# Two alternating SBUF homes for the left column half of the expert weights, read by TensorE through a register

## The chip, the cores and the metric

The kernel runs on one core of one Trainium2 chip. The metric is the device time of one execution in microseconds (us); lower is better. Everything is float32.

## What is computed

One layer of a hybrid encoder step on 336 tokens (64 sample tokens, 16 meta tokens, 256 prompt tokens) of width 1024: an mLSTM branch and a latent-attention branch, merged by gates, then a mixture of 32 experts with the top 4 chosen per token, then a last RMSNorm. The part that matters here is the mixture:

```python
def expert_block(args):
    xb, e = args
    gu = xb @ w_gu[e] + b_gu[e]                       # (block, 1024) @ (1024, 2048)
    gate = jnp.minimum(gu[:, :D_FF], SWIGLU_LIMIT)
    up = jnp.clip(gu[:, D_FF:], -SWIGLU_LIMIT, SWIGLU_LIMIT)
    hid = (up + 1.0) * gate * jax.nn.sigmoid(SWIGLU_ALPHA * gate)
    return hid @ w_dn[e] + b_dn[e]                    # (block, 1024) @ (1024, 1024)
```

Tokens are sorted by expert and cut into blocks that belong to one expert each. Each expert has 8 MB of gate and up weights and 4 MB of down weights, 12 MB in all; 32 experts make 384 MB that must come from HBM once.

## The kernel before

The kernel is written engine by engine with semaphores; nothing is scheduled by a tool. Until about 590 us it does the mixing branches, the output projection and the router, with its weights in panels of a tile called `ring`. From there on it runs the experts in blocks of 64 tokens (`BLK`). How many blocks an expert has is computed on the chip (`nbi` holds the number of all blocks, `bei[b]` the expert of block b, `firsti[e]` the number of the last block before expert e), so the loops of the expert stage run over register values.

The `ring` holds exactly one expert: twelve pieces of 1 MB (128 partitions by 2048 values). Eight are gate/up pieces, one for each 128 rows of the contraction (`up_w(k)`, k = 0 to 7), four are down pieces (`dn_w(j)`, j = 0 to 3). Each piece has its own semaphore (`up_in[k]`, `dn_in[j]`).

SyncE (SP) issues all weight loads in program order on one queue. Its loop over experts (L566 to L575) waits, piece by piece, until the last block of the expert before has read that piece (`m_up` counts gate/up steps of TensorE, eight to a block; `m_down` counts down steps, four to a block), and then loads the same piece of the next expert into the same place.

TensorE (PE) runs over blocks (loop at L1099). I call the four matmuls of one `gate_up(k)` or one `down(j)` a unit; the profile shows 8 matmul records for a unit, since a float32 matmul makes two. The two halves of the output columns go to the two halves of the PE array's columns. The work of neighbouring blocks is interleaved. One pass for block b is:

```python
tokens_turned(); bias(b + 1); hidden_turned(b)
gate_up(0, e1)
down(0, e); down(1, e); down(2, e)
gate_up(1, e1)
down(3, e)
for k in range(2, 8):
    gate_up(k, e1)
```

where `e` is the expert of block b and `e1` that of block b + 1. So the first gate/up unit of a block is run before the down units of the block before it. `gate_up(k)` (L1040, its last step L1046) waits for its own piece, `down(j)` (L1066) for its own. ScalarE (ACT), VectorE (DVE) and GpSimd (POOL) do the sigmoid, the clamps and products, the gather of the tokens' rows and the store of the results beside it. After the last block SP loads the results back (`y_turn`, L586) and DVE adds them and normalises.

Of the kernel before, what the change touches and what calls it, by code (L numbers as in the profile page):

```python
# [22 lines left out]
D = 1024  # L23
# [68 lines left out]
UPSLOT, DNSLOT = [4, 5, 3, 0], [1, 2]  # L92
# [104 lines left out]
def build(nc, i, o, x_rows_dram, y_rows_dram):  # L197
    with ExitStack() as ctx:
# [7 lines left out]
        ring = sb("ring", [128, 6 * SLOT])  # L206
        r_xt = sb("r_xt", [128, KD * NT])
        r_o = sb("r_o", [128, KD * NT])
        r_kv = sb("r_kv", [128, 3968])
        r_qk = sb("r_qk", [128, 16 * (NT + 3)])  # L210
        r_v = sb("r_v", [128, KD * NT])
# [3 lines left out]
        vec_rows = sb("vec_rows", [128, 128])  # L215
        conv_rows = sb("conv_rows", [48, 128])
# [3 lines left out]
        u_pad = sb("u_pad", [128, 2, NT + 6])  # L220
        sig = sb("sig", [128, 2, NT + 3])
# [10 lines left out]
        wrow = sb("wrow", [4, 2, NT])  # L232
        emat = sb("emat", [128, 2, NT])
        wib_hi = sb("wib_hi", [128, 2, NT])
# [14 lines left out]
        bd_rows = r_v[0:NE, 0:1024]  # L249
# [50 lines left out]
        g_ffn_b = r_v[:, 1216:2240]  # L300
        g_fin_b = r_xt[:, 0:1024]
        w_rt = r3(r_xt[:, 1024:1280], KD)
# [38 lines left out]
        inslot = r3(r_kv[:, 0:12 * BLK], 12)  # L341
        inblk = r3(r_kv[:, 1536:1536 + 12 * NB1], 12)
        spread = r3(r_o[:, 384:384 + 12 * NB1], 12)
        prod = r_o[:, 0:384].rearrange("p (t k e) -> p t k e", t=3, k=4)
        cmp6 = r_v[:, 2240:2240 + NE * 6].rearrange("p (e n) -> p e n", n=6)

        xg = r3(r_kv[:, 0:512], 8)
        hidT = r3(r_kv[:, 512:1024], 4)
        gt = r_kv[:, 1024:1536]
        up = r_kv[:, 2048:2560]  # L350
        sg = r_o[:, 0:512]
        gateT = r_o[0:NE, 2048:2048 + NT]
        hid = r_v[:, 0:512]
        xrow = r_v[0:BLK, 1216:2240]
        yrow = r_xt[:, 1280:1792]

        def up_w(k):
            at = UPSLOT[k // 2] * SLOT + 2 * D * (k % 2)
            return ring[:, at:at + 2 * D]
# [5 lines left out]

        def dn_w(j):
            at = DNSLOT[j // 2] * SLOT + 2 * D * (j % 2)
            return ring[:, at:at + 2 * D].rearrange("p (s f) -> p s f", s=2)
# [27 lines left out]
        up_in = [sem(f"up_in{n}") for n in range(8)]  # L396
        dn_in = [sem(f"dn_in{n}") for n in range(4)]
# [68 lines left out]
        gu = i["w_gate_up"][0].rearrange("e (k p) f -> p e k f", p=128)  # L466
        dn = i["w_down"][0].rearrange("e (j p s) f -> p e j (s f)", p=128, s=2)
# [5 lines left out]
        def _(sp):  # L473
# [73 lines left out]
            for k in range(4):  # L547
                sp.dma_start(up_w(k), gu[:, 0, k, :]).then_inc(up_in[k], 16)
# [6 lines left out]
            sp.dma_start(w_rt, i["w_router"][0].rearrange("(k p) e -> p k e", p=128)).then_inc(ld_late, 16)  # L555
            sp.dma_start(g_fin_b, i["g_final_norm"].rearrange("(a d) -> a d", a=1).broadcast_to([128, D])
                         ).then_inc(ld_late, 16)
            filled(sp, "ya", 7)
            for k in range(4, 8):
                sp.dma_start(up_w(k), gu[:, 0, k, :]).then_inc(up_in[k], 16)  # L560
            filled(sp, "out", 2, 0)
            filled(sp, "out", 2, 1)
            for j in range(4):
                sp.dma_start(dn_w(j).rearrange("p s f -> p (s f)"), dn[:, 0, j, :]).then_inc(dn_in[j], 16)
            sp.wait_ge(moe_tab, 1)
            with sp.Fori(1, NE) as e:  # L566
                before = sp.value_load(firsti[0:1, bass.ds(e, 1)].bitcast(I32), min_val=0, max_val=MAXB)  # L567
                for k in range(8):
                    sp.wait_ge(m_up, before * 8 + k + 1)
                    sp.dma_start(up_w(k), gu[:, bass.ds(e, 1), k, :].rearrange("p a f -> p (a f)")  # L570
                                 ).then_inc(up_in[k], 16)
                for j in range(4):
# [28 lines left out]
        def _(pe):  # L601
# [432 lines left out]
            def gate_up(k, e):  # L1034

                pe.wait_ge(up_in[k], 16 * e + 16)
                w = up_w(k)
                if k < 7:
                    for q in range(4):
                        ins = pe.matmul(half(gate_bank if q < 2 else up_bank, q % 2), xg[:, k, :],  # L1040
                                        w[:, 512 * q:512 * q + 512], start=False, stop=False, skip_group_check=True)
                    ins.then_inc(m_up, 1)
                    return
                for bank_, q0, done in ((gate_bank, 0, m_gate), (up_bank, 2, m_up)):
                    for t in range(2):
                        ins = pe.matmul(half(bank_, t), xg[:, 7, :], w[:, 512 * (q0 + t):512 * (q0 + t) + 512],  # L1046
                                        start=False, stop=True, skip_group_check=True)
# [77 lines left out]
            for j in range(4):  # L1125
                down(j, NE - 1)
# [966 lines left out]
```

## Time and profile before

| | us |
|---|---|
| three timed runs | 1670.5, 1674.56, 1681.05 (median 1674.56) |
| span of the profiled execution, first to last instruction | 1674.4 |
| TensorE busy in it | 1529.6 (91%) |
| mean DMA rate over the span | 286 GB/s |
| DMA rate in slices 17 to 19 of 40, inside the expert stage | 416, 419, 407 GB/s |

For the profiled execution only its span is given; it lies 0.2 us below the median of the timed runs. TensorE's busy time counts overlapping matmuls once. In the list of 40 slices of the span, the expert stage begins in slice 15.

### The profile page before, as it was taken

How to read it: one execution, taken by the hardware profiler on the slowest of the kernel's cores; microseconds unless marked ns; L12 is line 12 of the kernel's file. 1: busy time of each engine (PE TensorE's matmuls, PEld its weight loads, DVE VectorE, ACT ScalarE, POOL GpSimd, SP SyncE). 2: the span in 40 equal slices, each digit the busy share in tenths (PEclk: the TensorE clock that was granted, in tenths of full speed). 3: DMA queues.
4: the chain of work that ended last, by engine and by line, in shares of the span. 5: the costliest groups of instructions: out<-in, count | busy, mean ns of one | idle time of the engine just before them, and what ended most of it. 6: DMA issues, size and time to landing. Idle time of an engine off the chain costs nothing.

```text
span 1674.4 us, 20671 instructions
## 1 busy us (share of the span) xinstructions
PE 1529.6 (91%) x7178; PEld 703.5 (42%) x7179; DVE 354.8 (21%) x859; ACT 348.2 (21%) x672; POOL 125.6 (8%) x232
## 2 busy tenths in 40 slices
PE   8999999999999998887899988788999887998994
PEld 6676666666665433222233332222333222332331
DVE  2655422334211521010011010100111010101015
ACT  3535423534100211111111111101111110111111
POOL 0200000000000010000001000000101000010010
PEclk9999999999999999898999999889999997999996
DMA  7221232212464379999989899999899999579897
GB/s 262 92 79 57 95 109 78 76 51 101 139 237 166 134 288 409 416 419 407 417 311 415 353 415 417 412 411 421 312 368 393 412 414 402 215 309 411 324 409 265
DMA packets 92698, 478.17 MB, mean 286 GB/s; under 512 B 13096, under 2 KB 17053, under 8 KB 43507
## 3 DMA queue, kind: packets, MB, share of 16 engines
q1 hardware_dynamic: 84168, 461.47, 69.7%
q0 software_dynamic: 8096, 16.04, 2.9%
q8 instruction: 23, 0.38, 0.1%
q10 hardware_dynamic: 394, 0.15, 0.0%
q14 instruction: 17, 0.13, 0.0%
HBM read 472.06 MB, written 15.51 MB: 291 GB/s over the span
## 4 chain that ended last, share of the span: by engine, by line
PE 73%; DMA 18%; DVE 4%; issue 3%; SPq 1%; ACT 1%; ACTq 0%; DVEq 0%; POOLq 0%; POOL 0%
PE bank L613 28%; PE bank L1040 21%; DMA ring<-in_w_gate_up 17%; PE bank L1066 17%; PE bank L617 3%; PE bank L1046 1%; DVE r_kv L1494 1%; DVE r_v L1497 1%; PE bank L889 1%; DVE r_c L1497 1%; SPq L567 0%; PE bank L764 0%; DVE r_qk L1491 0%; SPq L574 0%; PE bank L884 0%
## 5 line engine op out<-in xcount | busy, mean ns | idle before, releaser
L1040 PE MATMUL bank<-ring,r_kv 128*64 128x512 f32 x2184 | 519.6, 623 | 89.7 <-DMA ring<-in_w_gate_up 89.0
L1040 PEld LDWEIGHTS bank<-ring,r_kv 128*64 128x64 f32 x2184 | 156.6, 142 | 397.7 <-issue 302.1
L1066 PE MATMUL bank<-ring,r_kv 128*64 128x512 f32 x1248 | 292.2, 612 | 0.7 <-ACT r_kv L1150 0.7
L613 PE MATMUL bank<-r_xt,ring 128*128 128x336 f32 x848 | 249.1, 448 | 1.1 <-ACT r_o L1150 0.9
L1491 DVE TENSOR_SCALAR r_kv<-bank 128x512 f32<-128x512 f32 (+1 forms) x80 | 55.0, 687 | 919.4 <-PE bank L1046 917.9
L613 PEld LDWEIGHTS bank<-r_xt,ring 128*128 128x128 f32 x848 | 158.1, 190 | 78.0 <-issue 5.6
L1066 PEld LDWEIGHTS bank<-ring,r_kv 128*64 128x64 f32 x1248 | 93.3, 144 | 198.2 <-issue 197.3
L1150 ACT ACTIVATE r_xt<-bank 128x512 f32<-128x512 f32 x39 | 23.3, 597 | 511.8 <-PE bank L1066 511.8
L1437 ACT ACTIVATE r_o<-r_kv 128x512 f32<-128x512 f32 x39 | 24.6, 631 | 318.2 <-DVE r_kv L1491 318.2
L617 PEld LDWEIGHTS bank<-const,r_v 64*128 64x128 f32 (+3 forms) x524 | 50.0, 157 | 77.2 <-DVE r_v L1497 43.9
L617 PE MATMUL bank<-const,r_v 64*128 64x64 f32 (+3 forms) x524 | 64.4, 259 | 10.6 <-DVE r_v L1497 10.4
L1046 PE MATMUL bank<-ring,r_kv 128*64 128x512 f32 x312 | 73.5, 592 | 0.0
L613 PE MATMUL bank<-ring 128*128 128x336 f32 (+2 forms) x288 | 69.1, 428 | 0.0
L1150 ACT ACTIVATE r_kv<-bank 128x512 f32<-128x512 f32 (+3 forms) x85 | 49.8, 586 | 91.5 <-PE bank L617 86.2
L613 PE MATMUL bank<-ring,r_kv 128*128 128x128 f32 (+4 forms) x192 | 59.2, 445 | 1.2 <-DVE r_kv L1494 1.2
L613 PEld LDWEIGHTS bank<-ring 128*128 128x128 f32 (+2 forms) x288 | 44.9, 188 | 20.8 <-issue 2.8
L1437 ACT ACT_TABLE_LOAD x39 | 50.0, 1283 | 12.8 <-ACT r_xt L1150 12.6
L1030 PE MATMUL bank<-bgu,r_qk 32*64 32x512 f32 x312 | 42.4, 612 | 9.1 <-DVE r_kv L1491 8.8
L2049 POOL COPY r_qk<-r_qk 128x1 uint32 x39 | 7.3, 186 | 559.2 <-ACT r_xt L1150 559.2
L2025 POOL DMA_INDIRECT r_v<-x_rows,r_qk x41 | 39.7, 968 | 47.1 <-POOL r_qk L2042 33.2
L2053 POOL DMA_INDIRECT y_rows<-r_xt,r_qk x39 | 40.4, 1037 | 34.4 <-POOL r_qk L2049 34.4
L613 PEld LDWEIGHTS bank<-ring,r_kv 128*128 128x128 f32 (+3 forms) x192 | 30.3, 182 | 28.8 <-issue 23.2
(257 smaller groups left out, 958.2 us busy)
## 6 DMA issues: line engine op xcount, KB each, us to landing
ring<-in_w_gate_up SPq DMA_DIRECT2D x256, 1024.0 KB, 16.4
ring<-in_w_down SPq DMA_DIRECT2D x128, 1024.0 KB, 14.6
ring<-in_w_in SPq DMA_DIRECT2D x12, 2048.0 KB, 8.0
ring<-in_w_proj_b SPq DMA_DIRECT2D x2, 2048.0 KB, 7.8
ring<-in_w_proj_a SPq DMA_DIRECT2D x2, 2048.0 KB, 9.7
ring<-in_w_out SPq DMA_DIRECT2D x2, 2048.0 KB, 8.0
ring<-y_rows SPq DMA_DIRECT2D x8, 512.0 KB, 9.1
ring<-in_w_uq SPq DMA_DIRECT2D x2, 1152.0 KB, 9.2
```

The source lines that it names most:

```text
L613: ins = pe.matmul(out, l, r, start=(n == 0), stop=(n == len(pairs) - 1), **kw)
L617: return pe.transpose(out, src, ident[0:src.shape[0], 0:src.shape[0]])
L1030: pe.matmul(half(gate_bank if q < 2 else up_bank, q % 2), pick[32 * q:32 * q + 32, :], bgu[32 * q:32 * q + 32, :], start=True, stop=False, ...
L1040: ins = pe.matmul(half(gate_bank if q < 2 else up_bank, q % 2), xg[:, k, :], w[:, 512 * q:512 * q + 512], start=False, stop=False, skip_gr ...
L1046: ins = pe.matmul(half(bank_, t), xg[:, 7, :], w[:, 512 * (q0 + t):512 * (q0 + t) + 512], start=False, stop=True, skip_group_check=True)
L1066: ins = pe.matmul(half(out_bank, t), hidT[:, 2 * (j % 2) + s, BLK * h:BLK * h + BLK], w[:, s, 512 * t:512 * t + 512], start=(j == 0 and s ...
L1150: return act.activation(out, src, ACT.Copy, scale=scale)
L1437: act.activation(sg, gt, ACT.Sigmoid, scale=ALPHA).then_inc(m_sig, 1)
L1491: return dve.tensor_scalar(out, a, s1, s2, op0, op1)
L1497: return dve.scalar_tensor_tensor(out=out, in0=a, scalar=s, in1=b, op0=op0, op1=op1)
L2025: pool.indirect_dma_start(xrow, None, x_rows_dram[:, :], bass.IndirectOffsetOnAxis(ap=column[0:BLK, :].bitcast(U32), axis=0), bounds_check ...
L2053: pool.indirect_dma_start(y_rows_dram[:, :], bass.IndirectOffsetOnAxis(ap=now[:, 1:2].bitcast(U32), axis=0), yrow, None, bounds_check=8 * ...
```

## The change

- The weights of an expert lie in HBM as one array `experts`, made on the host before the launch: half (0 left, 1 right), expert, piece 0 to 5, 128 partitions, 2048 values. Pieces are still 1 MB, and there are still twelve to an expert, six to a half. A piece 0 to 3 of one half holds two contraction steps (k = 2n and 2n + 1) for the 512 left (or right) columns of gate and of up; pieces 4 and 5 hold the down weights of j = 0, 1 and of j = 2, 3 for 512 output columns.
- `ring` grows from 24576 to 36864 values per partition: one home for the right half (`right`), two for the left half (`left[0]` for even experts, `left[1]` for odd ones). Tiles that are dead by the time of the experts (`r_xt`, `r_v`, `r_o`, `r_kv`) lie in the space of `left[1]`; small tiles of the expert stage move to other places.
- TensorE takes the left half from `own` or `own1`, a slice of `ring` at an offset kept in a register (even or odd expert); the right half has a fixed address. One unit waits for its left and its right piece together, and only every second unit has a wait.
- SP loads expert 0 and the left half of expert 1 before the loop, then goes through right(1), left(2), right(2), left(3), and so on, each of six pieces. A right piece waits for its last reader in the expert before (`m_up`, `m_down`); a left piece waits only for the landing of the same piece of the expert before.

```diff
+HALF = 6 * 2048
+EVEN, ODD = 3 * SLOT, 6 * SLOT
...
-        ring = sb("ring", [128, 6 * SLOT])
...
+        ring = sb("ring", [128, 9 * SLOT])
...
+        left = [ring[:, EVEN:EVEN + HALF], ring[:, ODD:ODD + HALF]]
+        right = ring[:, 0:HALF]
+
+        def piece(half, n):
+
+            return half[:, 2048 * n:2048 * n + 2048]
...
+            filled(sp, "ya", 7)
+            for n in range(2):
+                left_first(0, n)
+                right_first(n)
+            for n in range(2):
+                left_first(1, n)
+            filled(sp, "out", 2, 0)
+            for n in (2, 3):
+                right_first(n)
+            filled(sp, "out", 2, 1)
+            for n in (4, 5):
+                right_first(n)
+            for n in (4, 5):
+                left_first(1, n)
+            filled(sp, "lg", 2)
+            for n in (2, 3):
+                left_first(1, n)
...
-            with sp.Fori(1, NE) as e:
-                before = sp.value_load(firsti[0:1, bass.ds(e, 1)].bitcast(I32), min_val=0, max_val=MAXB)
-                for k in range(8):
-                    sp.wait_ge(m_up, before * 8 + k + 1)
-                    sp.dma_start(up_w(k), gu[:, bass.ds(e, 1), k, :].rearrange("p a f -> p (a f)")
-                                 ).then_inc(up_in[k], 16)
-                for j in range(4):
-                    sp.wait_ge(m_down, before * 4 + j + 1)
-                    sp.dma_start(dn_w(j).rearrange("p s f -> p (s f)"),
-                                 dn[:, bass.ds(e, 1), j, :].rearrange("p a f -> p (a f)")).then_inc(dn_in[j], 16)
+
+            def left_next(e, half):
+                for n in range(6):
+                    sp.wait_ge(left_in[n], 16 * e)
+                    sp.dma_start(piece(half, n), ex[0, n, :, bass.ds(e, 1), :].rearrange("p a f -> p (a f)")
+                                 ).then_inc(left_in[n], 16)
+
+            def right_next(e, before):
+                for n in range(6):
+                    if n < 4:
+                        sp.wait_ge(m_up, before * 8 + 2 * n + 2)
+                    else:
+                        sp.wait_ge(m_down, before * 4 + 2 * n - 6)
+                    sp.dma_start(piece(right, n), ex[1, n, :, bass.ds(e, 1), :].rearrange("p a f -> p (a f)")
+                                 ).then_inc(right_in[n], 16)
+
+            with sp.Fori(0, NE // 2 - 1) as pair:
+                odd = sp.snap(2 * pair + 1)
+                even = sp.snap(2 * pair + 2)
+                right_next(odd, sp.value_load(firsti[0:1, bass.ds(odd, 1)].bitcast(I32), min_val=0, max_val=MAXB))
+                left_next(even, left[0])
+                right_next(even, sp.value_load(firsti[0:1, bass.ds(even, 1)].bitcast(I32), min_val=0, max_val=MAXB))
+                left_next(sp.snap(2 * pair + 3), left[1])
+            right_next(NE - 1, sp.value_load(firsti[0:1, NE - 1:NE].bitcast(I32), min_val=0, max_val=MAXB))
...
+            def halves_in(n, e):
+
+                pe.wait_ge(left_in[n], 16 * e + 16)
+                pe.wait_ge(right_in[n], 16 * e + 16)
+
+            def gate_up(k, e, own):
+
+                if k % 2 == 0:
+                    halves_in(k // 2, e)
+                for bank_, q, done in ((gate_bank, 0, m_gate), (up_bank, 1, m_up)):
+                    at = 1024 * k + 512 * q
+                    for t, w in ((0, own), (1, right)):
+                        ins = pe.matmul(half(bank_, t), xg[:, k, :], w[:, at:at + 512], start=False, stop=(k == 7),
+                                        skip_group_check=True)
+                    if k == 7 or q == 1:
+                        ins.then_inc(done, 1)
...
+            def down(j, e, own):
+
+                if j % 2 == 0:
+                    halves_in(4 + j // 2, e)
...
+                own = ring[:, bass.ds(pe.snap(e % 2 * (ODD - EVEN) + EVEN), HALF)]
+                own1 = ring[:, bass.ds(pe.snap(e1 % 2 * (ODD - EVEN) + EVEN), HALF)]
```

SP's loop before, at the border between gate/up and down pieces of one expert (an ISA row is a register operation, which may carry a wait):

```order
L569 REGISTER_ALU
L570 ISA [waits m_up]
L570 DMA ring<-in_w_gate_up 128x2048
L573 ISA
L574 ISA [waits m_down]
L574 DMA ring<-in_w_down 128x2048
```

SP's loop now, at the end of a right half and the begin of the left half that follows:

```order
L599 ISA
L600 ISA [waits m_down]
L600 DMA ring<-in_experts 128x2048
L599 REGISTER_ALU
L600 ISA [waits m_down]
L600 DMA ring<-in_experts 128x2048
L590 ISA
L591 ISA [waits left_in0]
L591 DMA ring<-in_experts 128x2048
L591 ISA [waits left_in1]
```

Before, the last down piece of an expert is followed by its successor's gate/up piece 0; now, the last right piece is followed by the six left pieces of the next expert, and only then comes right piece 0.

PE's loop before, from `gate_up(0)` on:

```order
L1036 ISA [waits m_xg]
L1040 MATMUL bank<-ring,r_kv 64x512 [waits up_in0]
L1040 MATMUL bank<-ring,r_kv 64x512 x3
L1061 ISA [waits yrow_free,m_hidT]
L1066 MATMUL bank<-ring,r_kv 64x512 [waits dn_in0]
L1066 MATMUL bank<-ring,r_kv 64x512 x3
```

PE's loop now, at the same place:

```order
L1071 ISA [waits m_xg]
L1081 ISA [waits right_in0,left_in0]
L1081 MATMUL bank<-ring,r_qk 64x512 x2
L1081 ISA
L1081 MATMUL bank<-ring,r_qk 64x512 x2
L1071 ISA [waits yrow_free,m_hidT]
L1102 ISA [waits right_in4,left_in4]
L1102 MATMUL bank<-ring,r_qk 64x512 x2
```

A register operation stands ahead of every second matmul, 24 of them in a pass, and the waits for weights stand on such operations and no longer on matmuls.

## Rows read from the trace of the kernel before

**Rows 1.** The page: the span, and the group of the down matmuls

```profile
span 1674.4 us, 20671 instructions
...
L1066 PE MATMUL bank<-ring,r_kv 128*64 128x512 f32 x1248 | 292.2, 612 | 0.7 <-ACT r_kv L1150 0.7
```

**Rows 2.** Stretches (us, busy by engine, PE clock, DMA share, GB/s)

```profile
537.00:566.00 29.00, 29.00 (x93) 13.50 (x92) 7.08 (x18) 6.07 (x11) 1.10 (x2) 1.00 0.09 36
566.00:590.00 24.00, 20.24 (x146) 12.00 (x144) 17.27 (x58) 4.41 (x12) 1.56 (x2) 0.93 0.49 194
651.00:830.00 179.00, 144.95 (x666) 48.67 (x664) 17.01 (x30) 20.36 (x28) 14.49 (x23) 0.89 1.01 414
978.00:1155.00 177.00, 143.90 (x658) 48.28 (x656) 17.00 (x30) 20.86 (x29) 15.26 (x23) 0.88 1.01 415
1306.00:1424.00 118.00, 94.34 (x428) 31.66 (x426) 11.34 (x20) 13.03 (x19) 9.90 (x15) 0.87 1.01 410
1424.00:1527.00 103.00, 101.14 (x504) 35.18 (x502) 11.34 (x20) 16.71 (x22) 10.83 (x18) 1.00 0.72 288
1527.00:1550.00 23.00, 16.89 (x76) 5.68 (x74) 2.83 (x5) 1.83 (x3) 2.04 (x3) 0.85 1.01 422
```

**Rows 3.** Waits: us in total, times, longest

```profile
PE bank L1040 <- DMA ring<-in_w_gate_up: 89.0, 17, 7.1
```

**Rows 4.** Timeline of SP, expert stage: start us, us, what, times

```profile
617.86 7.20 SPq L574 DMA_DIRECT2D ring<-in_w_down  x4
...
827.44 7.20 SPq L574 DMA_DIRECT2D ring<-in_w_down  x4
...
874.81 7.20 SPq L574 DMA_DIRECT2D ring<-in_w_down  x4
883.28 9.02 SPq L570 DMA_DIRECT2D ring<-in_w_gate_up  x8
898.50 7.20 SPq L574 DMA_DIRECT2D ring<-in_w_down  x4
...
1093.04 7.20 SPq L574 DMA_DIRECT2D ring<-in_w_down  x4
...
1123.92 7.20 SPq L574 DMA_DIRECT2D ring<-in_w_down  x4
...
1423.27 7.20 SPq L574 DMA_DIRECT2D ring<-in_w_down  x4
...
1494.33 7.20 SPq L574 DMA_DIRECT2D ring<-in_w_down  x4
...
1549.94 7.20 SPq L574 DMA_DIRECT2D ring<-in_w_down  x4
...
1597.31 7.20 SPq L574 DMA_DIRECT2D ring<-in_w_down  x4
...
1620.99 7.20 SPq L574 DMA_DIRECT2D ring<-in_w_down  x4
```

**Rows 5.** Timeline of PE, a pass without a wait for weights

```profile
891.73 0.71 PE L617 MATMUL bank<-const,r_v 64*128 64x64 f32 x8
892.66 1.09 PE L1030 MATMUL bank<-bgu,r_qk 32*64 32x512 f32 x8 [0.23 <-DVE r_kv L1491]
...
894.66 1.94 PE L1040 MATMUL bank<-ring,r_kv 128*64 128x512 f32 x8
...
903.30 1.89 PE L1066 MATMUL bank<-ring,r_kv 128*64 128x512 f32 x8
```

**Rows 6.** Timeline of PE, a pass with such a wait

```profile
759.25 3.68 PE L1040 MATMUL bank<-ring,r_kv 128*64 128x512 f32 x8 [5.13 <-DMA ring<-in_w_gate_up]
...
770.05 1.88 PE L1066 MATMUL bank<-ring,r_kv 128*64 128x512 f32 x8
```

**Rows 7.** Line L570 in 1468 to 1470 us, one load onto idle DMA

```profile
L570 SPq DMA_DIRECT2D ring<-in_w_gate_up x1: 336/336/336, 1468.9 to 1468.9; - x1
...
DMA to landing us min/median/max: 4.9/4.9/4.9
```

**Rows 8.** A register operation of PE's sequencer: times, ns min/median/max

```profile
L1061 PEldq FUSED_REGOPS  x38: 37/37/37, 614.8 to 1617.9; - x38
```

More of the change, by code:

```diff
@@ L546, in _, with left_first, right_first @@
             sp.dma_start(bd_rows, i["b_down"][0]).then_inc(ld_late, 16)
-            for k in range(4):
-                sp.dma_start(up_w(k), gu[:, 0, k, :]).then_inc(up_in[k], 16)
+            def left_first(e, n):
+                sp.dma_start(piece(left[e % 2], n), ex[0, n, :, e, :]).then_inc(left_in[n], 16)
+            def right_first(n):
+                sp.dma_start(piece(right, n), ex[1, n, :, 0, :]).then_inc(right_in[n], 16)
+            for n in range(2, 6):
+                left_first(0, n)
             filled(sp, "g", 3)
@@ L1032, in bias @@
                               start=True, stop=False, skip_group_check=True)
[L1034 to L1047, printed above, removed]
-                    ins.then_inc(done, 1)
+            def halves_in(n, e):
[11 more added lines that the diff above has]
+                        ins.then_inc(done, 1)
             def hidden_turned(b):
@@ L1055, in hidden_turned @@
                         at = 128 * (2 * j + s)
-                        ins = turn(ht_bank[:, at:at + 128], hid[:, 256 * j + s:256 * j + 256:2])
+                        ins = turn(ht_bank[:, at:at + 128], hid[:, at:at + 128])
                 ins.then_inc(m_turn, 1)
-            def down(j, e):
-                pe.wait_ge(dn_in[j], 16 * e + 16)
-                w = dn_w(j)
-                h = j // 2
+            def down(j, e, own):
+                if j % 2 == 0:
+                    halves_in(4 + j // 2, e)
                 for s in range(2):
-                    for t in range(2):
-                        ins = pe.matmul(half(out_bank, t), hidT[:, 2 * (j % 2) + s, BLK * h:BLK * h + BLK],
-                                        w[:, s, 512 * t:512 * t + 512], start=(j == 0 and s == 0),
-                                        stop=(j == 3 and s == 1), skip_group_check=True)
+                    at = 8192 + 512 * (2 * j + s)
+                    for t, w in ((0, own), (1, right)):
+                        ins = pe.matmul(half(out_bank, t), hidT[:, 2 * (j % 2) + s, BLK * (j // 2):BLK * (j // 2) + BLK],
+                                        w[:, at:at + 512], start=(j == 0 and s == 0), stop=(j == 3 and s == 1),
+                                        skip_group_check=True)
                 ins.then_inc(m_down, 1)
@@ L1095, in _ @@
                         down_bias(banks[n], n // 2, n % 2).then_inc(bd_full, 1)
-                gate_up(k, 0)
+                gate_up(k, 0, left[0])
             pe.wait_ge(bd_free, 6)
@@ L1108, in _ @@
                 pe.wait_ge(m_xg, b + 2)
-                gate_up(0, e1)
+                gate_up(0, e1, own1)
                 pe.wait_ge(m_hidT, b + 1)
                 pe.wait_ge(yrow_free, b + 1)
-                down(0, e)
-                down(1, e)
-                down(2, e)
-                gate_up(1, e1)
-                down(3, e)
+                down(0, e, own)
+                down(1, e, own)
+                down(2, e, own)
+                gate_up(1, e1, own1)
+                down(3, e, own)
                 for k in range(2, 8):
-                    gate_up(k, e1)
+                    gate_up(k, e1, own1)
             pe.wait_ge(m_xrow, 16 * nb + 16)
@@ L1125, in _ @@
             for j in range(4):
-                down(j, NE - 1)
+                down(j, NE - 1, left[1])
         @block.scalar
```

105 lines of the change are left out of this document (51 added, 54 removed).

## The prediction

> **What bounds the kernel now.** I read the page first, then the stretches, the waits of PE, SP's timeline, and single passes of PE's loop. The page gives a span of 1674.4 us, and 1248 records for the down matmuls: 32 of them (4 units of 8) make a block, so there are 39 blocks on 32 experts, seven more than experts [rows 1]. The stretches show two regimes in the expert stage. From 651 to 830 us DMA is fully busy at 414 GB/s while PE works 145 of 179 us. From 1424 to 1527 us PE works 101 of 103 us while DMA has a share of 0.72 [rows 2]. So neither is the bound all the time: DMA needs about 31 us for an expert, PE 23.7 us for a block, and an expert with two blocks lets DMA rest because the one home is full. The sum of this is 89.0 us in 17 waits of PE for weights [rows 3].
>
> SP's timeline gives the map. SP issues the down pieces of expert e when `down(0)` of the last block of expert e - 1 is done, so the starts of these groups lie one expert apart. In a DMA-bound stretch that is 1123.92 - 1093.04 = 30.88 us, or 2.57 us for each of twelve pieces. Where DMA is ahead it is 898.50 - 874.81 = 23.69 us. Five gaps of 47.4 us are experts with two blocks (the first from 827.44 to 874.81, the last from 1549.94 to 1597.31), and one gap of 71.1 us (1423.27 to 1494.33) is an expert with three [rows 4]. That accounts for the seven extra blocks. From the first group (617.86) to the last (1620.99) are 1003.1 us and 37 passes: 20 at 23.69 and 17 at 31.1 [rows 4].
>
> **The order of the loads is the main term.** The change gives the left half a second home, but SP still issues everything on one queue in program order. After right piece 5 of expert e, which waits for `down(3)` of the last block of e - 1, come the six left pieces of e + 1, and only behind them right piece 0 of e + 1. PE needs this last one for `gate_up(0)` of e + 1. In PE's order `gate_up(0)` of the next block stands ahead of all down units of the present one, so `down(3)` of expert e, which frees right piece 5 of e + 1, comes after it. This closes a ring: `down(3)` of e - 1, eight pieces through the queue, `gate_up(0)` of e + 1, six units to `down(3)` of e. For an expert with one block its length is:
>
> - from the end of `down(3)` to the issue: 903.30 + 1.89 = 905.19 [rows 5], and the last of SP's four issues begins at 898.50 + 7.20 - 0.33 = 905.37 [rows 4, 7]; 0.2 us;
> - the first piece onto idle DMA: 4.9 us from issue to landing [rows 7];
> - seven more pieces at 2.57 us: 18.0 us [rows 4]. SP issues eight loads in 9.02 us [rows 4], so it is not what they wait for;
> - from the start of `gate_up(0)` after such a stall to the end of `down(3)`: 770.05 + 1.88 - 759.25 = 12.7 us [rows 6]. Without a stall it is 903.30 + 1.89 - 894.66 = 10.5 us [rows 5]; the first unit after the stall takes 3.68 us instead of 1.94, and the granted clock of that stretch is 0.89 against 1.00 in one without such waits [rows 2].
>
> Together 35.8 us. Before, an expert with one block cost 23.7 us or, behind DMA, 30.9 us; the ring is longer than both, so no lead that DMA may have gained can shorten it. DMA is then not full: right pieces 4 and 5 are asked for only in the middle of the ring, and the queue runs empty ahead of them.
>
> Which changes of expert pay it? There are 31. The first is free, since left(1) is loaded ahead and right(1) follows block 0 piece by piece. The change out of an expert with more than one block is free: its successor's left half comes in during the first block, and the right pieces then find the queue empty. That is six. The other 24 pay. With 24 passes at 35.8 and 13 at 23.69 the stage from 617.86 to the last group takes 859.2 + 308.0 = 1167.2 us instead of 1003.1: +164 us. Parts ahead of 617.86 and behind 1620.99 are kept (below).
>
> The Trainium skill, page "DMA: Bandwidth & Descriptors", section "Queues, rings and completion order", says that each DMA engine takes descriptors in ring order, but that completions are not FIFO across engines. By the first half the sum above stands; by the second, right piece 0 could land well ahead of its place, and the sum would go to that of the second rival below. The wait rows fit the first half.
>
> **Bounds of the ring.** Low: pieces at 1.049 MB / 414 GB/s = 2.53 us [rows 2], no slow clock (10.5 us): 0.2 + 4.9 + 17.7 + 10.5 = 33.3 us, or +104 us in all. High: 0.6 us more for the landing, 2.61 us a piece, 13.2 us in PE for a longer slow stretch: 37.2 us, or +198 us. These last three are estimates, made by widening the rows above by a few per cent. I take the middle term, since it is measured in passes of this loop.
>
> **The register reads.** PE gets 24 register operations in a pass. The nearest row is of its own: 37 ns for one of them [rows 8]. So they make 0.9 us of the sequencer's time, in a pass of 23.7 us. At a loop border the sequencer of before goes through two register loads and several such operations, and the first transpose still starts without an idle time [rows 5], so it runs ahead of the array by more than that. I take 0. No row shows a matmul with a register address; from above, each operation could stop the array like the one that waits for DVE ahead of the bias, 0.23 us [rows 5], which makes the third rival. If the cover of the queue is gone after a stall, 12 operations of 37 ns lie in the ring: 0.4 us a ring, inside the range. A gain from below is excluded, since the number and shape of the matmuls are the same.
>
> **The coarser waits.** One wait now stands for two units and two pieces. Behind a stalled `gate_up(0)` on PE are the five down and gate units that free the right pieces, and the stores; that is in the ring already. Later units do not wait: right pieces 1 to 3 land 2.6 us apart, and PE needs piece 1 only 12.7 us after piece 0.
>
> **The early loads.** 18 pieces instead of 12 come ahead of the loop. Six more are 15.4 us of DMA. In 537 to 566 us the DMA share is 0.09 and in 566 to 590 us 0.49 [rows 2], so they fit in; the first gather of tokens may come 0 to 3 us later. I take 0. The moved small tiles change no instruction that is on the way; one buffer less, one wait more for the last gain vector, which is loaded a thousand us before its use.
>
> **Sum.** 1674.4 + 164 = 1838 us of span; since the span lies 0.2 us below the median of the runs shown, the same number is my time. Own range 1778 to 1872.
>
> **The rivals.** First, the intended effect: DMA gets up to six pieces ahead, 15.4 us, at every rest. The Trainium skill, "Trainium Kernel Development and Optimization", section "Best Practices", advises double-buffering to overlap DMA with compute, which points this way. In the four stretches where DMA is full, PE idles 34, 33, 24 and 6 us [rows 2]; three of them would lose 15.4 us each and the last all of its 6 and 2 of slow clock: -54 us, 1620 us. For it speaks that DMA rests between them (share 0.72 [rows 2]). Against it: it needs right piece 0 to arrive without the six left pieces ahead of it. It decides as soon as the ring is shorter than 23.7 us, so if `gate_up(0)` were served within 11 us of `down(3)`.
>
> Second, the order costs nothing but the lead: the queue never empties and each of the 24 changes takes the 30.9 us of twelve pieces: 24 x 30.88 + 308.0 - 1003.1 = +46 us, 1720 us. Against it: right pieces 4 and 5 cannot be issued before `down(1)` and `down(3)`.
>
> Third, register operations stop the array: 12 x 0.23 = 2.8 us more in each ring and 24 x 0.23 = 5.5 us in each free pass, 24 x 2.8 + 13 x 5.5 = 139 us on top, 1977 us. Against it speaks the gapless loop border [rows 5].
>
> **Chances.** Forecast 0.85; first rival 0.05; second 0.04; third 0.04; something between, such as a faster first landing, 0.02. A measurement of this kernel tells about 1% from no change, 17 us. Faster by over 1% is the first rival, 0.05. Within 1% would take a mixture that I see no mechanism for, 0.03. Slower 0.92. The range leaves out most of the rivals: 1785 to 1872.
>
> **What would show it.** Right: some 24 waits of PE for `in_experts` of about 35.8 - 23.7 - 2.2 = 10 us each, 240 us in all, at `gate_up(0)`; SP's groups of right piece 4 and 5 some 36 us apart; a DMA rate near 12.6 MB / 35.8 us = 350 GB/s in the stretch that was full at 414, with PE's clock below 1.00. Wrong: waits of 5 us or fewer with DMA full (second rival), no waits behind the first rest (first), or gaps inside runs of matmuls with no wait for weights (third).

## The result, and the profile after

The changed kernel takes 1869.11 us (median of four runs, 1865.72 to 1870.8) against 1673.19 us for the kernel before beside it: a ratio of 1.1162, 95% interval [1.1131, 1.1193]. The forecast was 1838 us, range 1785 to 1872. Direction, place and size are as forecast; the point lies 31 us too low, and the time stands 3 us below the upper end of the range.

Page of the changed kernel, against 1674.4 us in [rows 1]:

```profile
span 1863.9 us, 21605 instructions
```

Its waits (us in total, times, longest), the answer to [rows 3]:

```profile
PE bank L1081 <- DMA ring<-in_experts: 262.4, 24, 11.9
```

There are 24 waits, all at line L1081, which is `gate_up`, and none at the down units. Their mean is 10.9 us; before there were 17 of 5.2 us.

Timeline of SP in the changed kernel, the answer to [rows 4]. L600 issues right pieces, L591 left pieces:

```profile
658.93 3.09 SPq L591 DMA_DIRECT2D ring<-in_experts  x6
663.56 32.27 SPq L600 DMA_DIRECT2D ring<-in_experts  x6
696.11 3.10 SPq L591 DMA_DIRECT2D ring<-in_experts  x6
700.13 32.80 SPq L600 DMA_DIRECT2D ring<-in_experts  x6
```

The six left pieces go out in one burst of 3.1 us. The six right pieces before them are spread over 32 us, since each waits for its reader. One left group begins 696.11 - 658.93 = 37.2 us after the other. Between the first left group of the loop (at 623.22) and the last (at 1783.41) there are 29 gaps: five of 47.2 us (experts of two blocks), one of 70.8 (three blocks), and 23 rings of 35.7 to 38.1 us, 37.1 in the mean. The 24th ring ends with the last expert, behind which no left group follows.

One ring in the timeline of PE (L1081 is a gate/up unit, L1102 a down unit):

```profile
656.26 1.88 PE L1102 MATMUL bank<-ring,r_qk 128*64 x8
657.98 10.47 PE L1081 MATMUL bank<-ring,r_qk 128*64 x48
...
682.79 3.68 PE L1081 MATMUL bank<-ring,r_qk 128*64 x8 [11.50 <-DMA ring<-in_experts]
686.25 5.63 PE L1102 MATMUL bank<-ring,r_qk 128*64 x24
691.71 1.89 PE L1081 MATMUL bank<-ring,r_qk 128*64 x8
693.43 1.89 PE L1102 MATMUL bank<-ring,r_qk 128*64 x8
```

`down(3)` ends at 656.26 + 1.88 = 658.14 us. The six gate units behind it still run; then PE waits 11.5 us for right piece 0. `gate_up(0)` starts at 682.79, and the next `down(3)` ends at 695.32: 37.18 us for the ring.

The landings of the first and the last of the ring's eight pieces:

```profile
L600 SPq DMA_DIRECT2D ring<-in_experts x1: 333/333/333, 658.3 to 658.3; - x1
...
DMA to landing us min/median/max: 5.2/5.2/5.2
...
L600 SPq DMA_DIRECT2D ring<-in_experts x1: 347/347/347, 663.6 to 663.6; - x1
...
DMA to landing us min/median/max: 18.9/18.9/18.9
```

Right piece 5 lands 5.2 us after its issue, right piece 0 only 18.9 us after its own, at 682.5: it stood behind the six left pieces. In this ring the pieces land in the order of issue, 2.4 to 3.8 us apart. The Trainium skill, "DMA: Bandwidth & Descriptors", section "Queues, rings and completion order", was weighed for this: ring order holds here, and the freedom of completions that it also names did not let right piece 0 pass the others.

Stretches of the changed kernel, the answer to [rows 2]:

```profile
651.00:830.00 179.00, 122.86 (x566) 41.15 (x562) 14.17 (x25) 18.53 (x25) 12.84 (x20) 0.83 0.87 342
667.00:670.00 3.00, 2.77 (x24) 1.06 (x20) 2.25 (x5) 1.23 (x2) 0.39 (x1) 1.00 1.01 427
670.00:673.00 3.00, 1.06 (x8) 0.42 (x4) 0.58 (x1) 0.60 (x1) 0.96 (x1) 1.00 1.02 431
673.00:676.00 3.00, 0.00 (x0) 0.00 (x0) 0.00 (x0) 0.00 (x0) 0.00 (x0) 0.54 1.05 392
676.00:679.00 3.00, 0.00 (x0) 0.00 (x0) 0.00 (x0) 0.00 (x0) 0.00 (x0) 0.50 0.99 348
```

Where DMA was full at 414 GB/s it now moves 342, and PE works 123 instead of 145 of 179 us. Neither engine is full: each waits for the other in turn. While PE waits, its granted clock falls to 0.50, the lower of its two levels (1.2 GHz), and the first unit after the wait takes 3.68 instead of 1.94 us.

GpSimd's timeline in the same ring, the store of the result rows and the gather of token rows:

```profile
660.11 1.03 POOL L2092 DMA_INDIRECT y_rows<-r_c,r_qk  x1 [0.89 <-POOL r_qk L2088]
...
670.68 0.96 POOL L2064 DMA_INDIRECT usig<-x_rows,r_qk  x1 [0.85 <-POOL r_qk L2081]
```

The gather is issued at 670.68, and from 673 to 679 us the rate falls from 431 to 392 and 348 GB/s while DMA stays busy. The gather comes 11.7 us after the first left piece of each ring, so this falls in the middle of the ring's eight pieces every time.

The register operations of PE's sequencer, the answer to [rows 8]:

```profile
L1081 PEldq FUSED_REGOPS  x608: 46/46/127, 611.5 to 1823.1; - x152
...
L1102 PEldq FUSED_REGOPS  x304: 46/46/102, 612.9 to 1812.8; - x152
```

There are 912 of them, 24 in each of 38 passes, of 46 ns.

### The profile page after: what moved, and what is told of

The parts are those of the page before. It is cut to its first block, busy times and chain, and to the rows that moved or that the text cites. A ratio compares the mean times of both kernels' runs of the same rounds, so it can differ in the third digit from the quotient of the medians.

```text
span 1863.9 us, 21605 instructions
## 1 busy us (share of the span) xinstructions
PE 1544.6 (83%) x7178; PEld 704.3 (38%) x7179; DVE 355.3 (19%) x859; ACT 347.9 (19%) x672; POOL 126.1 (7%) x232
## 4 chain that ended last, share of the span: by engine, by line
PE 64%; DMA 25%; SPq 4%; issue 3%; DVE 3%; ACT 1%; ACTq 0%; DVEq 0%; POOL 0%; POOLq 0%
PE bank L648 25%; DMA ring<-in_experts 24%; PE bank L1081 19%; PE bank L1102 15%; SPq L591 3%; PE bank L652 2%; DVE r_qk L1535 1%; DVE r_qk L1532 1%; PE bank L924 1%; SPq L600 1%; DVE r_c L1535 1%; PE bank L799 0%; SPq L608 0%; DMA ring<-y_rows 0%; DVE r_qk L1529 0%
## 5 line engine op out<-in xcount | busy, mean ns | idle before, releaser
L1081 PE MATMUL bank<-ring,r_qk 128*64 (+1 forms) x2496 | 599.1, 630 | 263.1 <-DMA ring<-in_experts 262.4
L648 PE MATMUL bank<-ring 128*128 128x336 f32 (+11 forms) x1648 | 450.1, 432 | 2.4 <-DVE ring L1532 1.2
L1081 PEld LDWEIGHTS bank<-ring,r_qk 128*64 128x64 f32 x2496 | 182.1, 143 | 621.5 <-issue 620.6
L648 PEld LDWEIGHTS bank<-ring 128*128 128x128 f32 (+3 forms) x1648 | 285.4, 187 | 153.6 <-issue 40.5
L1102 PE MATMUL bank<-ring,r_qk 128*64 (+1 forms) x1248 | 299.1, 623 | 0.7 <-ACT r_qk L1188 0.7
L1529 DVE TENSOR_SCALAR r_qk<-bank 128x512 f32<-128x512 f32 (+1 forms) x79 | 54.1, 685 | 1110.7 <-PE bank L1081 1110.4
L1102 PEld LDWEIGHTS bank<-ring,r_qk 128*64 128x64 f32 x1248 | 96.5, 148 | 207.4 <-issue 206.5
L1188 ACT ACTIVATE r_c<-bank 128x512 f32<-128x512 f32 (+6 forms) x74 | 35.4, 478 | 711.3 <-PE bank L1102 704.7
L1188 ACT ACTIVATE r_qk<-bank 128x512 f32<-128x512 f32 x79 | 47.2, 597 | 83.9 <-PE bank L652 78.8
L1188 ACT ACTIVATE ring<-bank 128x336 f32<-128x336 f32 (+13 forms) x121 | 44.2, 366 | 86.3 <-PE bank L652 40.5
L1475 ACT ACT_TABLE_LOAD x39 | 50.0, 1283 | 12.7 <-ACT r_c L1188 12.7
L2092 POOL DMA_INDIRECT y_rows<-r_c,r_qk x39 | 40.6, 1040 | 34.4 <-POOL r_qk L2088 34.4
L2064 POOL DMA_INDIRECT usig<-x_rows,r_qk x41 | 39.6, 966 | 47.4 <-POOL r_qk L2081 33.2
L652 PE MATMUL bank<-const,r_qk 128*128 128x128 f32 (+3 forms) x207 | 32.4, 284 | 10.9 <-DVE r_qk L1535 10.4
L652 PEld LDWEIGHTS bank<-const,r_qk 128*128 128x128 f32 (+3 forms) x207 | 21.2, 132 | 47.2 <-DVE r_qk L1535 43.9
```

The costliest lines, as they stand in the source:

```text
L648: ins = pe.matmul(out, l, r, start=(n == 0), stop=(n == len(pairs) - 1), **kw)
L652: return pe.transpose(out, src, ident[0:src.shape[0], 0:src.shape[0]])
L1081: ins = pe.matmul(half(bank_, t), xg[:, k, :], w[:, at:at + 512], start=False, stop=(k == 7), skip_group_check=True)
L1102: ins = pe.matmul(half(out_bank, t), hidT[:, 2 * (j % 2) + s, BLK * (j // 2):BLK * (j // 2) + BLK], w[:, at:at + 512], start=(j == 0 and s ...
L1188: return act.activation(out, src, ACT.Copy, scale=scale)
L1475: act.activation(sg, gt, ACT.Sigmoid, scale=ALPHA).then_inc(m_sig, 1)
```

## The experiments

My theory: the order of the loads closes a ring through SP's queue, and that ring is the whole loss. The rivals: the loss lies in the layout, in the coarser waits or in the register reads; or two homes give nothing whatever the order. All kernels compute the full result.

**The order undone, both homes kept (e_inter).**

```diff
-right_next(odd, sp.value_load(firsti[0:1, bass.ds(odd, 1)].bitcast(I32), min_val=0, max_val=MAXB))
-left_next(even, left[0])
+for n in range(6):
+    right_one(odd, before, n)
+    left_one(even, left[0], n)
```

The edit is shortened here: in the kernel the loop stands in a helper for odd and even experts.

> Two homes, register reads, waits and layout as in the changed kernel; only SP's order differs: each right piece of expert e is followed at once by the same left piece of e + 1, so no more than eleven pieces with free homes lie between right piece 0 and the next right piece 0, and none of them waits for down(3) right ahead of gate_up(0). Theory (the ring in the order of the loads): the 24 waits of 10.9 us go, DMA is full again in the stretches, PE waits for weights some 90 to 110 us in all as before the change, 1675 to 1700 us. No gain over the kernel before, since the single right half still lets DMA get no further ahead in the order in which PE needs the pieces. First rival of the prediction (two homes give the lead as soon as the order is right): about 1620 us. Rival layout or register reads (halves of 1 MB pieces, smaller registers' path): stays above 1800 us.

Measured: 1680.51 us, ratio to before 1.0032 [1.0016, 1.0047]. Its waits and its first full stretch:

```profile
PE bank L1086 <- DMA ring<-in_experts: 102.6, 17, 7.7
```

```profile
651.00:830.00 179.00, 141.68 (x656) 47.93 (x654) 17.00 (x30) 20.36 (x28) 14.45 (x23) 0.88 1.01 414
```

The 24 waits are 17 again and DMA is full at 414 GB/s, as before the change. Two homes, register addresses, halves and coarse waits are all still there; so the order alone makes 189 of the 196 us. No gain over the kernel before appears, as the theory said.

**The ring shortened (e_four, e_two).** Some of the left pieces go out behind right piece 3, the rest behind right piece 5.

```diff
-right_next(odd, sp.value_load(firsti[0:1, bass.ds(odd, 1)].bitcast(I32), min_val=0, max_val=MAXB))
-left_next(even, left[0])
+for n in range(6):
+    right_one(odd, before, n)
+    for q in [(), (), (), (0, 1), (), (2, 3, 4, 5)][n]:     # e_four
+    for q in [(), (), (), (0, 1, 2, 3), (), (4, 5)][n]:     # e_two
+        left_one(even, left[0], q)
```

The edit is shortened as above; each kernel has one of the two inner loops.

> As the changed kernel, but left pieces 0 and 1 of the next expert are issued behind right piece 3, and only left pieces 2 to 5 behind right piece 5: six instead of eight pieces in the ring. Theory (ring): each of the 24 rings is two pieces, 5.2 us, shorter, 37.3 to about 32.1 us, so 1869 - 24 x 5.2 = about 1744 us; waits of PE for in_experts fall from 10.9 to about 5.7 us. Second rival (12 pieces a change of expert whatever the order): the same time as the changed kernel, 1869, or 1720 if the order costs only the lead. Third rival (register operations): no change.

> As the changed kernel, but left pieces 0 to 3 of the next expert behind right piece 3 and only 4 and 5 behind right piece 5: four pieces in the ring. Theory (ring): a ring of 37.3 - 4 x 2.6 = 26.9 us is shorter than the 30.9 us that DMA needs for an expert, so the ring no longer decides and the time comes down to the DMA bound, 1680 to 1700 us, not to the 1620 us that a further 5.2 us less per change of expert would give. Second rival (only the number of pieces matters): no step from e_four.

Measured: e_four 1745.63 us, 1.0420 [1.0384, 1.0456], 2 us from the forecast; e_two 1712.82 us, 1.0225 [1.0205, 1.0244], 13 us above the forecast's upper end. SP's timeline in e_four (L598 right, L590 left):

```profile
658.60 2.15 SPq L590 DMA_DIRECT2D ring<-in_experts  x4
662.25 6.46 SPq L598 DMA_DIRECT2D ring<-in_experts  x4
668.99 0.85 SPq L590 DMA_DIRECT2D ring<-in_experts  x2
684.85 5.48 SPq L598 DMA_DIRECT2D ring<-in_experts  x2
690.52 2.50 SPq L590 DMA_DIRECT2D ring<-in_experts  x4
```

The groups of four are 690.52 - 658.60 = 31.9 us apart, which is also the mean of the 23 rings: the ring lost its two pieces, 5.2 us. In e_two the ring no longer decides, but the waits show why it does not come down to the time before:

```profile
PE bank L1086 <- DMA ring<-in_experts: 115.6, 24, 8.1
```

```profile
651.00:830.00 179.00, 147.18 (x674) 49.52 (x672) 17.01 (x30) 22.24 (x30) 15.41 (x24) 0.89 1.01 414
```

DMA is full, yet 24 changes of expert still wait, 4.8 us each, not 17. Its rings are 30.6 us apart in the mean. This is the second rival of the prediction, by which the order costs nothing but the lead: all 24 changes at the pace of DMA, 30.9 us for twelve pieces, worked out there as 1720 us. My expectation for e_two had left that out.

**The gather out of the ring (e_gather).** The forecast's ring was 1.4 us too short. GpSimd's gather for the coming block is held back until the first down unit of the present one.

```diff
 pool.wait_ge(idx_now, 2 * b + 1)
 pool.sem_inc(pool_goes, 1)
+pool.wait_ge(m_down, 4 * b + 1)
+pool.sem_inc(pool_goes, 1)
 rows_in(now[:, 0:1])
```

> As the changed kernel, but GpSimd's gather of the token rows for the block after next waits for the first down unit of the current one (m_down), which moves it out of the time in which the eight pieces of the ring load. Theory (the ring came out 1.5 us longer than forecast since gather and store of rows fall beside its eight pieces in every pass): each of 24 rings gets about 1 to 1.3 us shorter, 1869 - 24 to 31 = 1838 to 1845 us, and the steps between landings of the ring's pieces come back to 2.5 us. Rival (the step of 2.7 us is the price of this layout or of the queue): unchanged within 5 us.

Measured: 1837.71 us, 1.0967 [1.0935, 1.0998], 31 us below the changed kernel. Its waits:

```profile
PE bank L1081 <- DMA ring<-in_experts: 241.5, 24, 10.6
```

The mean wait is 10.1 us instead of 10.9, and the mean gap between left groups (23 rings) falls from 37.1 to 35.9 us; 24 times 1.2 us is 28 of the 31 us. The two stretches in which the changed kernel's rate fell to 392 and 348 GB/s:

```profile
673.00:676.00 3.00, 0.00 (x0) 0.00 (x0) 0.00 (x0) 0.17 (x1) 0.00 (x0) 0.77 0.99 421
676.00:679.00 3.00, 0.00 (x0) 0.00 (x0) 0.00 (x0) 0.00 (x0) 0.00 (x0) 0.50 1.02 429
```

Here they are the middle of a ring as well, and the rate stays. The gather is now issued at 690.10 us, where DMA has work to do for only part of the time (a share of 0.30 from 688 to 691 us). The forecast's ring of 35.8 us is that of a kernel whose gather lies elsewhere.

**One home (e_one) and one home read through a register (e_onereg).**

```diff
-own = ring[:, bass.ds(pe.snap(e % 2 * (ODD - EVEN) + EVEN), HALF)]
-own1 = ring[:, bass.ds(pe.snap(e1 % 2 * (ODD - EVEN) + EVEN), HALF)]
+own = own1 = left[0]                                                       # e_one
+zero = pe.value_load(bei[0:1, 0:1].bitcast(I32), min_val=0, max_val=1)     # e_onereg
+own = own1 = ring[:, bass.ds(pe.snap(zero * (ODD - EVEN) + EVEN), HALF)]   # e_onereg
```

In both, SP loads left and right piece n of the next expert on the same wait, one behind the other.

> The new layout in HBM (halves, pieces of two units), the coarser waits and the moved tiles, but one home for the left half at a fixed address, and left and right piece of a pair loaded one behind the other on the same wait, as in the kernel before. Theory (order alone costs): 1675 to 1700 us; the coarser waits cost at most the landing of one piece more (2.6 us) at each of some 17 waits, +0 to 44 us. Rival (layout or coarser waits carry a good part of the loss): 1720 us or more.

> As e_one (one left home, pairs loaded on the same wait), but TensorE takes the left half at an address that it computes into a register, always the same place: the price of the register reads alone. Theory (the register operations run ahead of the array and cost nothing): 1697 us as e_one, within 5 us. Third rival (each register operation stops the array 0.23 us): 24 x 0.23 = 5.5 us in each pass that does not wait for DMA, at least 13 of them, so 1768 us or more.

Measured: e_one 1696.79 us, 1.0124 [1.0094, 1.0153]; e_onereg 1697.22 us, 1.0129 [1.0108, 1.0150]. The register reads cost 0.4 us, which is nothing that can be measured: the two intervals leave room for some 6 us either way, and the third rival wanted 71 us or more. What e_one lost against the kernel before stands in its waits:

```profile
PE bank L1061 <- DMA ring<-in_experts: 109.6, 24, 8.5
```

```profile
651.00:830.00 179.00, 143.61 (x652) 51.88 (x650) 17.01 (x30) 20.36 (x28) 14.15 (x22) 0.88 1.01 415
```

The waits are 20.6 us more than the 89.0 of [rows 3], and the time is 21 us more; DMA is full at 415 GB/s, so the new layout does not slow the transfers. I put the price on the coarser waits, which show where no ring hides them: `gate_up(0)` now wants two pieces, and both are asked for only after `gate_up(1)` of the block before. No run takes the coarser waits out alone.

**What two homes are worth (e_lead, e_lead2).** In the order of e_inter a lead in left pieces is lost again, since every one is loaded behind its right piece. So SP here looks at the block counts and takes an order to suit: after an expert of several blocks the next left half goes first, while the right half is still read, and then three left pieces of the expert after it; otherwise left and right in pairs, without the pieces that are there already. `rests` and `rested` are the block counts of the last expert and of the one before it, the last number says how many left pieces are there already.

```diff
+with sp.If(rests < 2):
+    with sp.If(rested < 2):
+        pairs(e, before, par, 0)
+    with sp.Else():
+        pairs(e, before, par, 3)
+with sp.Else():
+    with sp.If(rested < 2):
+        ahead(e, e1, before, par, 0)
+    with sp.Else():
+        ahead(e, e1, before, par, 3)
```

> Two homes and register reads as in the changed kernel, but SP looks at the number of blocks of the last two experts and takes one of four orders: after an expert of one block left and right pieces in pairs, in the order of need; after an expert of several blocks all left pieces of the next expert ahead, while the right half is still read, and then left pieces 0 to 2 of the one after it between the right pieces. Theory (a second home is worth something only where an order in the queue lets it run ahead at a rest without closing a ring): the three long stretches in which DMA is full each begin with three to six pieces fewer to load, 7.7 to 15.4 us; I take three: 3 x 7.7 = 23 us under the kernel before, about 1652 us, range 1630 to 1675. First rival of the prediction in full: 1620 us. Rival (SP's branches or the single right half give it all back): 1680 us as e_inter or more.

Measured: 1688.80 us, 1.0082 [1.0064, 1.0099]; a miss, slower than e_inter. SP's timeline in e_lead (L598 right, L590 left):

```profile
731.70 0.33 SPq L590 DMA_DIRECT2D ring<-in_experts  x1
736.34 0.33 SPq L598 DMA_DIRECT2D ring<-in_experts  x1
741.97 0.34 SPq L590 DMA_DIRECT2D ring<-in_experts  x1
```

At 736.34 the last right piece of an expert goes out. The next issue is left piece 0 of the following expert, whose home has been free since the pass before, and which still goes out only 5.6 us later. At the borders before and after it is 9.8 and 10.0 us, and behind an expert of several blocks up to 12.2 us. What stands between them are SP's branches and, at every second border, the jump back to the start of its loop. In two stretches of 30 us DMA runs short:

```profile
690.00:720.00 30.00, 25.42 (x116) 8.61 (x116) 2.83 (x5) 3.71 (x5) 2.57 (x4) 0.88 0.94 387
...
750.00:780.00 30.00, 23.96 (x101) 7.79 (x102) 1.08 (x3) 2.25 (x3) 1.21 (x2) 0.83 0.95 388
```

and the page's list of queues has a queue of instructions with 85 packets, where the changed kernel has 18:

```profile
q14 instruction: 85, 0.70, 0.1%
```

In e_lead2 the same decision stands behind right piece 3, where SP waits for TensorE anyway.

> The four orders of e_lead, but SP's decision stands behind right piece 3, where SP waits 7 us or more for TensorE anyway, and no longer between right piece 5 and the next left piece 0, where e_lead's SP issued nothing for 5.6 to 12 us at each expert. Theory (SP's jumps cost e_lead its lead, DMA ran short behind them: 387 to 407 GB/s where the kernel before has 411 to 418): DMA is full again in the three long stretches, passes there come down from 32.3 to 31 us, 13 or so passes by 1.3 us, and with the lead of three pieces at each of the three stretches (7.7 us each) the time goes under the kernel before: 1650 to 1670 us. Rival (the single right half gives the lead back whatever the jumps): 1680 us or more.

Measured: 1680.90 us, 1.0024 [1.0013, 1.0034]; a miss too, and at the time that the rival gave. It is 8 us better than e_lead, but the 85 packets are still there, and SP still falls silent behind right piece 3, while left piece 4 could have gone (lines as in e_lead):

```profile
634.92 0.33 SPq L598 DMA_DIRECT2D ring<-in_experts  x1
638.77 0.35 SPq L590 DMA_DIRECT2D ring<-in_experts  x1
...
718.15 0.33 SPq L598 DMA_DIRECT2D ring<-in_experts  x1
719.58 0.34 SPq L590 DMA_DIRECT2D ring<-in_experts  x1
...
748.95 0.33 SPq L598 DMA_DIRECT2D ring<-in_experts  x1
758.79 0.35 SPq L590 DMA_DIRECT2D ring<-in_experts  x1
```

At 634.92 SP enters its loop from above: 3.85 us, with the reads of the block counts in it. At 718.15 it goes on to the second expert of the loop body: 1.4 us. At 748.95 it jumps back to the start of the loop: 9.8 us, for the same reads as at the first entry. All 13 jumps back take 9.3 to 11.4 us.

**The same orders without branches (e_static), a better order (e_best).** The 366 loads are written out one by one (`ORDER` lists them), each behind the wait for its home, for the block counts of this input, so these two kernels serve this input only: they measure what an order is worth.

```diff
-with sp.Fori(0, NE // 2 - 1) as pair:
...
+for word in ORDER:
+    h, (e, n) = word[0], map(int, word[1:].split("."))
+    before = last_of[e - 1 if h == "r" else e - 2]
...
```

> The load order that e_lead and e_lead2 arrive at by branches, here written out for all experts with the block counts of this input (so SP has no loop and no branch in the expert stage). Theory (what a second home is worth is there, and SP's branches ate it): no silent stretch of SP behind a branch, DMA at 411 to 418 GB/s in the three long stretches, 1652 us, range 1640 to 1668. Rival (the single right half gives the lead back, branches or not): 1677 us or more.

> As e_static, but the order of the 366 loads is a better one: summed up piece by piece (2.6 us a piece, 1.72 us a unit of TensorE, a piece no earlier than its home is free) with the left pieces put ahead wherever DMA would rest and the right pieces as near to their release as possible; with an explicit wait of each left piece for the last reader of its home. Theory (two homes can give the first rival's lead if the order allows it at every rest): 40 to 49 us under the kernel before, 1626 to 1636 us. Rival (half of a lead at most, since six pieces of an expert have one home only): 1650 us or more.

Measured: e_static 1649.77 us, 0.9847 [0.9826, 0.9868]; e_best 1633.49 us, 0.9758 [0.9739, 0.9777]. Both are as the theory said, and the rival of e_lead and e_lead2, that the single right half gives the lead back, is out. Two stretches in which DMA rests in the kernel before, with the first two experts of two blocks and with the expert of three (its three passes, which e_best comes to 38 us earlier):

```profile
820.00:990.00 170.00, 164.03 (x812) 57.23 (x812) 19.84 (x35) 25.83 (x35) 18.03 (x28) 0.99 0.94 374
1423.00:1494.00 71.00, 69.61 (x352) 24.25 (x350) 8.50 (x15) 11.12 (x15) 7.72 (x12) 1.00 0.59 236
```

The same in e_best:

```profile
820.00:990.00 170.00, 154.64 (x776) 53.48 (x772) 19.85 (x35) 24.07 (x33) 17.07 (x27) 0.99 1.00 402
1385.00:1456.00 71.00, 69.61 (x351) 24.02 (x348) 8.51 (x15) 11.12 (x15) 7.70 (x12) 1.00 0.77 305
```

So the first rival's mechanism is real: with the right order, two homes of one half keep DMA at work through an expert with two blocks, and the kernel gains 42 us. The prediction's number for it was 54. Through the expert with three blocks DMA still rests, but less: a share of 0.77 in place of 0.59. An order like that of e_best for any block counts, and three homes shared by both halves, were not tried.

**The orders with short code (e_small).** A kernel for any block counts: the branches of e_lead2, but one loop body for odd and even experts, and short conditional pieces in place of four whole bodies.

```diff
+def border(e, e1, e2, before, before1, rested, own, other):
+    for n in (4, 5):
+        with sp.If(rested < 2):
+            left_one(e, own, n)
+        right_one(e, before, n)
+    ...
```

> The same four orders as e_lead2 and e_static, chosen by SP from the block counts, but SP's loop body is written once for odd and even experts (the left home is an address in a register), with short conditional pieces in place of four whole bodies, so that the loop's code is some four times smaller than that of e_lead2. Theory (e_lead and e_lead2 lost their lead to the loading of SP's code behind branches: 85 packets on a queue of instructions against 20 in e_static): the packets of that queue fall back to 25 or fewer, no silent stretch of SP of 5 us or more behind a branch while homes are free, and the time comes to that of e_static, 1650 us, up to 1660. Rival (the branches themselves or the register arithmetic of SP cost the time, whatever the size of the code): 1670 to 1681 us as e_lead2.

Measured: 1651.78 us, 0.9855 [0.9828, 0.9881]. It is the time of e_static. From its page and its stretches:

```profile
q14 instruction: 18, 0.15, 0.0%
```

```profile
651.00:830.00 179.00, 148.16 (x692) 49.97 (x690) 17.00 (x30) 21.15 (x29) 15.23 (x23) 0.90 1.01 413
```

SP's timeline at a jump back to the start of its loop (the same lines again):

```profile
747.44 0.34 SPq L598 DMA_DIRECT2D ring<-in_experts  x1
750.93 0.35 SPq L590 DMA_DIRECT2D ring<-in_experts  x1
```

SP branches at least as often as in e_lead2; the extra packets of instructions are gone, a jump back takes 3.5 us in place of 9.8, and the loss is gone. So the loss went with the length of the code that SP jumps over and back to, not with the branching. That SP was loading code in each silent stretch is inferred from the packets and from the first entry of the loop; no view shows the load itself. The Trainium skill, "Advanced Engine Details and Errata", gives a compare-and-branch about 108 ns (section "Control Flow Timing") and the instruction cache two lines of 256 instructions (section "ISA Cache"). No view here times one branch; in e_small an issue behind one conditional comes 0.84 us after the one before it (701.71 to 702.55 us), and 0.57 us without a conditional (708.58 to 709.15 us), so a conditional with its comparison costs some 0.3 us here. The two lines fit that long bodies were fetched again and again in e_lead and e_lead2; what that costs, 5.6 to 12 us of silence at a border, is read from these two timelines alone.

## Why the prediction was right, and where its sum was off

**The map of the stage: right.** 24 changes of expert pay and the others are free. There are 24 waits, all at `gate_up(0)`; passes of an expert's further blocks run at 23.6 us.

**The order of the loads is the main term: right, and shown.** Undone (e_inter) it takes 189 us away, shortened by two pieces (e_four) 24 times 5.2 us; the ring goes out of play where it is shorter than twelve pieces (e_two).

**The terms of the ring.** From the end of `down(3)` to the issue: 0.2 us forecast, 0.19 measured. First landing: 4.9 forecast, 5.2 measured. The seven further pieces: 18.0 us at 2.57 forecast, 19.0 at 2.71 measured. From the last landing to `gate_up(0)`: not in the sum, 0.3 measured. PE's part: 12.7 forecast, 12.5 measured. The sum is 37.2 instead of 35.8 us; 24 times 1.4 us is 33 us, and 31 us were missing. The term of the sum that was mis-sized is **"seven more pieces at 2.57 us: 18.0 us [rows 4]"**. The 2.57 us came from a stretch where twelve pieces share the store and the gather of a pass. In the ring both fall beside the same eight pieces every time, while the four pieces outside it have the queue to themselves. e_gather moved the gather out, the rate in the ring no longer fell, and the time came to 1837.7 us, by the forecast's 1838. My high bound of 2.61 us a piece, a widening by a few per cent, was too narrow for this; the ring of 37.2 us that the high bound allows comes out all the same, since it widens the first landing and PE's part too. That the time lies inside the range is luck to this extent.

**The register reads: right.** 0 us forecast; e_onereg against e_one says 0.4 us, at 46 ns an operation where the row of before gave 37.

**The coarser waits: right here, not in general.** In the ring they cost nothing, as forecast. Where DMA sets the pace, the waits and the time are 21 us longer with them (e_one), which the prediction's reason, "right pieces 1 to 3 land 2.6 us apart", does not cover, since there it is the first unit that waits for more.

**The early loads: right.** They delay nothing: the first expert's `gate_up(0)` starts at 588.84 us, 2.0 us earlier than the 590.87 of the kernel before. No run shows why it is earlier.

**The rivals.** The first fell for this kernel by its own condition (right piece 0 behind six left pieces) and holds in part with another order: 42 us in e_best, 23 us in e_small. The second is e_two, 1713 against its 1720 us. The third is excluded by e_onereg.

## What to carry to other kernels

A second buffer is worth what the order of its loads lets it be: on a queue that is served in order, follow each load to what it waits for and to who needs what stands behind it; if that path comes back to its start and is longer than a pass of either engine, its length is the time of a pass, whatever the buffers hold. A lead can be stored only while DMA would rest, so look for the rests first, and let the pieces that have one home go in front whenever the compute engine is close behind. Take the price of a transfer from a stretch that has the same other traffic beside it, not from a mean over a full pass.

## What the runs showed of the hardware that was not expected

Long branch bodies have a price even on an engine that only issues loads: with 85 packets on the queue of instructions in place of 18, SP's jump back to the start of its loop took 9.3 to 11.4 us in place of 3.5, and the kernel lost 29 us (e_lead2 against e_small). A gather of 64 token rows beside a full queue lowered the rate from 431 to 392 and 348 GB/s over some 6 us, with the DMA share still at 0.99 or more. A matmul that takes its weights' address from a register cost nothing measurable, 912 operations of 46 ns for 0.4 us in the time.
